# The feed-forward block's weights: high half times both halves of the operand in one matmul

**Trace summary.** The page is one execution under the profiler, slowest core; times in us unless marked ns, Lnnn a source line. Parts: engine busy times, 40 slices in busy tenths (PEclk is TensorE's granted clock), DMA queues, the critical chain, the costliest instruction groups (busy, mean ns, idle before and its releaser), DMA issues.

```text
span 1068.9 us, 17178 instructions
## 1 busy us (share of the span) xinstructions
PE 938.7 (88%) x7056; PEld 867.8 (81%) x7056; DVE 709.9 (66%) x1057; ACT 503.7 (47%) x725; POOL 42.5 (4%) x84
## 2 busy tenths in 40 slices
PE   5799698587799899897997898986989979999996
PEld 3588465457799899886997898986979979999996
DVE  3986647745955599977748796545458587566553
ACT  3634766667645554225334356446242445444441
POOL 0001000100000000100001200000000000000000
PEclk9799898798899899998999898997988989999998
DMA  9737756752456368874724954432334646666661
GB/s 378 287 103 222 243 171 227 254 193 82 119 178 195 140 182 289 286 248 141 275 94 180 356 177 121 132 118 60 99 99 123 177 156 202 189 180 181 194 201 57
DMA packets 57920, 195.27 MB, mean 183 GB/s; under 512 B 7921, under 2 KB 13169, under 8 KB 56434
## 3 DMA queue, kind: packets, MB, share of 16 engines
q1 hardware_dynamic: 46322, 152.23, 44.1%
q0 software_dynamic: 11520, 41.95, 11.5%
HBM read 188.44 MB, written 1.05 MB: 177 GB/s over the span
## 4 chain that ended last, share of the span: by engine, by line
PE 53%; DVE 19%; DMA 11%; ACT 7%; SPq 6%; issue 4%; DVEq 0%; ACTq 0%
PE ps L505 15%; PE ps L506 14%; PE ps L507 14%; SPq L407 6%; DVE w_lo L1230 5%; DMA raw<-in_stream 5%; DMA modw<-in_mod_w 4%; PE px L562 3%; ACT w_hi L866 2%; DMA m<-in_mod_w 2%; DVE modw L1264 2%; PE px L469 2%; DVE dump L1585 1%; DVE t L1250 1%; PE ps L573 1%
## 5 line engine op out<-in xcount | busy, mean ns | idle before, releaser
L1230 DVE TENSOR_TENSOR w_lo<-raw,w_hi 128x1024 fp32r<-128x1024 f32 x232 | 280.1, 1223 | 181.0 <-ACT w_hi L866 180.5
L866 ACT ACTIVATE w_hi<-raw 128x1024 fp32r<-128x1024 f32 x232 | 243.5, 1055 | 170.5 <-DMA raw<-in_stream 170.4
L505 PE MATMUL ps<-h_hi,w_hi 128*128 128x256 f32 (+1 forms) x928 | 280.3, 302 | 44.7 <-DVE w_lo L1230 29.6
L506 PE MATMUL ps<-h_lo,w_hi 128*128 128x256 f32 (+1 forms) x928 | 275.2, 297 | 0.0
L507 PE MATMUL ps<-h_hi,w_lo 128*128 128x256 f32 (+1 forms) x928 | 275.0, 296 | 0.0
L505 PEld LDWEIGHTS ps<-h_hi,w_hi 128*128 128x128 f32 x928 | 183.9, 198 | 54.8 <-DVE w_lo L1230 35.6
L506 PEld LDWEIGHTS ps<-h_lo,w_hi 128*128 128x128 f32 x928 | 184.0, 198 | 3.9 <-issue 1.2
L507 PEld LDWEIGHTS ps<-h_hi,w_lo 128*128 128x128 f32 x928 | 183.5, 198 | 2.6
L505 PE MATMUL ps<-h2o_hi,w_hi 128*128 128x256 f32 x352 | 107.0, 304 | 29.4 <-DVE w_lo L1230 13.0
L507 PE MATMUL ps<-h2o_hi,w_lo 128*128 128x256 f32 x352 | 104.1, 296 | 0.0
L506 PE MATMUL ps<-h2o_lo,w_hi 128*128 128x256 f32 x352 | 104.0, 296 | 0.0
(11 more groups left out here) (301 smaller groups left out, 1730.8 us busy)
## 6 DMA issues: line engine op xcount, KB each, us to landing
raw<-in_stream SPq DMA_DIRECT2D x252, 512.0 KB, 3.7
modw<-in_mod_w POOLq DMA_DIRECT2D x80, 512.0 KB, 6.0
m<-in_mod_w SPq DMA_DIRECT2D x8, 1024.0 KB, 16.2
shifts<-upad SPq DMA_DIRECT2D x128, 35.5 KB, 3.7
c_row<-in_c_rows SPq DMA_DIRECT2D x3, 512.0 KB, 6.5
ctxT<-in_ctxT SPq DMA_DIRECT2D x1, 1024.0 KB, 4.9
x<-in_xT SPq DMA_DIRECT2D x1, 1024.0 KB, 7.0
ctx2T<-in_ctx2T SPq DMA_DIRECT2D x1, 1024.0 KB, 6.8
```

Of the source, the lines that this page charges most:

```text
L505: pe.matmul(o, wh, hi, start=start, stop=False)
L506: pe.matmul(o, wh, lo, start=False, stop=False)
L866: act.activation(w_hi[split[0] % HI_RING][:], raw[n % RING][:], ACT.Copy).then_inc(w_hi_ready, 1)
L1230: v.tensor_tensor(w_lo[n % RING][:], raw[n % RING][:], w_hi[split[0] % HI_RING][:].bitcast(F32), ALU.subtract).then_inc(w_lo_ready, 1)
```

**Timings so far.**

| | us |
|---|---|
| median of 3 runs | 1072.86 |
| lowest, highest | 1071.97, 1073.68 |
| the profiled execution | 1070.74 |
| its span | 1068.9 |
| TensorE busy | 938.7 |
| VectorE busy | 709.9 |
| ScalarE busy | 503.7 |
| up projection, TensorE's first to last start | 862.2 to 992.8 |
| down projection | 992.8 to 1056.3 |

**Reference program.**

```python
def swiglu(h, w_up, w_down):
    a, b = jnp.split(h @ w_up, 2, axis=-1)
    return (jax.nn.silu(a) * b) @ w_down
...
        h2 = modulate_2(rmsnorm_2(x, g_ffn[l]), mod[:, 3, None], mod[:, 4, None])
        x = x + mod[:, 5, None] * swiglu(h2, w_up[l], w_down[l])
    return rmsnorm_2(x, g_final)
```

**Patch.** For each k TensorE now does two matmuls. The high half and the low half of the operand lie in one tensor, `h3` or `ffn`, and w_hi times both is one matmul of 512 columns into both halves of the bank; w_lo times the high half goes on top of the first 256 columns. The result is the sum of the bank's two halves. In the up stage ScalarE copies the second half of ua's bank into sa, VectorE adds the first half to it and frees the bank, and ScalarE applies Silu in place. For ub ScalarE copies the second half into ff and VectorE adds the first; then follow product, rounding and subtraction. In the down stage VectorE adds the second half times the gate to x in `dsum`, and the first half times the gate to that.

```diff
--- before.py
+++ after.py
@@ -285,11 +285,14 @@
 
         sq4 = at("sq4", W, [KT, T])
         t4 = at("t4", W + 8, [KT, T])
-        h3_hi, h3_lo = at("h3_hi", W + 16, [KT, T], F32R), at("h3_lo", W + 24, [KT, T], F32R)
-        ff_hi, ff_lo = at("ff_hi", W + 32, [FT, T], F32R), at("ff_lo", W + 54, [FT, T], F32R)
+        h3 = at("h3", W + 16, [2, KT, T], F32R)
+        h3_hi, h3_lo = h3[:, 0], h3[:, 1]
+        ffn = at("ffn", W + 32, [2, FT, T], F32R)
+        ff_hi, ff_lo = ffn[:, 0], ffn[:, 1]
         v4 = at("v4", W + 76, [2, T])
         sa = at("sa", W + 78, [4, T])
         ff = at("ff", W + 82, [4, T])
+        dsum = at("dsum", W + 86, [2, T])
         sq5 = at("sq5", W, [KT, T])
 
 
@@ -354,6 +357,7 @@
         dve_step = sem("dve_step")
         act_step = sem("act_step")
         out_done = sem("out_done")
+        up_lo, ua_silu = sem("up_lo"), sem("ua_silu")
 
         modA = [columns(KT), columns(KT)]
         modS = [columns(KT), columns(KT)]
@@ -837,16 +841,41 @@
             for t in range(1, KT):
                 thirds("wo", t, lambda k: m_hi[:, k, :], lambda k: m_lo[:, k, :])
             stats(px[0], lambda k: sq4[:, k, :], 6 * KT)
-            h3 = (lambda k: h3_hi[:, k, :], lambda k: h3_lo[:, k, :])
-            side_by_side([("ua", 0), ("ub", 0), ("ua", 1), ("ub", 1)], *h3, (h_ready, 3 * KT))
+            def two(o, wh, wl, halves_of, start, stop):
+
+                if start:
+                    pe.matmul(o[:, :], wh, halves_of, start=True, stop=False)
+                mm = pe.matmul(o[:, 0:T], wl, halves_of[:, 0], start=False, stop=False)
+                if not start:
+                    mm = pe.matmul(o[:, :], wh, halves_of, start=False, stop=stop)
+                return mm
+
+            first_up = [("ua", 0), ("ub", 0), ("ua", 1), ("ub", 1)]
+            for k in range(KT):
+                pe.wait_ge(h_ready, 3 * KT + k + 1)
+                for name, t in first_up:
+                    wh, wl = split_weights(name, t)
+                    o = bank_of(name, t) if k == 0 else psum_of(name, t)
+                    mm = two(o, wh[:, k, :], wl[:, k, :], h3[:, :, k, :], k == 0, k == KT - 1)
+                    if k == KT - 1:
+                        mm.then_inc(tile_done, 1)
             for t in range(2, FT):
-                thirds("ua", t, *h3)
-                thirds("ub", t, *h3)
+                for name in ("ua", "ub"):
+                    wh, wl = split_weights(name, t)
+                    o = bank_of(name, t)
+                    for k in range(KT):
+                        mm = two(o, wh[:, k, :], wl[:, k, :], h3[:, :, k, :], k == 0, k == KT - 1)
+                    mm.then_inc(tile_done, 1)
             for t in range(KT):
                 for n, name in enumerate(("d0", "d1", "d2")):
-                    thirds(name, t, lambda k: ff_hi[:, n * KT + k, :], lambda k: ff_lo[:, n * KT + k, :],
-                           tiles=min(KT, FT - n * KT), first=(n == 0), last=(n == 2),
-                           ready=(ff_ready, n * KT) if t == 0 else None)
+                    wh, wl = split_weights(name, t)
+                    o = psum_of(name, t) if n else bank_of(name, t)
+                    for k in range(min(KT, FT - n * KT)):
+                        if t == 0:
+                            pe.wait_ge(ff_ready, n * KT + k + 1)
+                        mm = two(o, wh[:, k, :], wl[:, k, :], ffn[:, :, n * KT + k, :], n == 0 and k == 0,
+                                 n * KT + k == FT - 1)
+                    mm.then_inc(tile_done, 1)
             stats(px[0], lambda k: sq5[:, k, :], 7 * KT)
 
 
@@ -1208,8 +1237,12 @@
             for t in range(FT):
                 done("ua", t)
                 if t >= 4:
-                    emptied(act, "ub", t - 4)
-                act.activation(sa[:, t % 4, :], psum_of("ua", t)[:, 0:T], ACT.Silu).then_inc(free_of("ua", t), 1)
+                    act.wait_ge(ff_ready, t - 3)
+                act.activation(sa[:, t % 4, :], psum_of("ua", t)[:, T:2 * T], ACT.Copy).then_inc(up_lo, 1)
+                emptied(act, "ua", t)
+                act.activation(sa[:, t % 4, :], sa[:, t % 4, :], ACT.Silu).then_inc(ua_silu, 1)
+                done("ub", t)
+                act.activation(ff[:, t % 4, :], psum_of("ub", t)[:, T:2 * T], ACT.Copy).then_inc(up_lo, 1)
             for t in range(KT):
                 done("d2", t)
                 squares("d0", t, sq5)
@@ -1895,17 +1928,29 @@
             S.do(tt_(gate3, mod[:, 9 * KT:10 * KT], col("b_mod_2", 5 * KT, KT), ALU.add))
             S.sync()
             for t in range(FT):
-                ahead("ua", t)
-                emptied(v, "ua", t)
+                done("ua", t)
+                a, b = psum_of("ua", t), psum_of("ub", t)
+                v.wait_ge(up_lo, 2 * t + 1)
+                tt_(sa[:, t % 4, :], a[:, 0:T], sa[:, t % 4, :], ALU.add).then_inc(free_of("ua", t), 1)
                 done("ub", t)
                 fr = ff[:, t % 4, :]
-                v.tensor_tensor(fr, psum_of("ub", t)[:, 0:T], sa[:, t % 4, :], ALU.mult).then_inc(free_of("ub", t), 1)
+                v.wait_ge(up_lo, 2 * t + 2)
+                tt_(fr, b[:, 0:T], fr, ALU.add).then_inc(free_of("ub", t), 1)
+                v.wait_ge(ua_silu, t + 1)
                 emptied(v, "ub", t)
+                S.do(tt_(fr, fr, sa[:, t % 4, :], ALU.mult))
+                S.sync()
                 S.do(v.tensor_copy(ff_hi[:, t, :], fr))
                 S.sync()
                 v.tensor_tensor(ff_lo[:, t, :], fr, ff_hi[:, t, :].bitcast(F32), ALU.subtract).then_inc(ff_ready, 1)
             for t in range(KT):
-                add_to_x("d2", t, gate3)
+                done("d2", t)
+                xt, d, o = x[:, t, :], dsum[:, t % 2, :], psum_of("d2", t)
+                S.do(v.scalar_tensor_tensor(out=d, in0=o[:, T:2 * T], scalar=gate3[:, t:t + 1], in1=xt, op0=ALU.mult,
+                                            op1=ALU.add))
+                S.sync()
+                v.scalar_tensor_tensor(out=xt, in0=o[:, 0:T], scalar=gate3[:, t:t + 1], in1=d, op0=ALU.mult,
+                                       op1=ALU.add).then_inc(free_of("d2", t), 1)
             rstd(10, px[0][:, 0:T], D, EPS, v4[:, 0, :], v4[:, 1, :], 11)
             for k in range(KT):
                 v.scalar_tensor_tensor(out=x[:, k, :], in0=x[:, k, :], scalar=col("g_final_2", k), in1=v4[:, 1, :],
```

**Forecast.** TensorE bounds the kernel before; after the change a VectorE-ScalarE ring bounds the up stage. Ring, start and wait cost 4.5 us, the down projection returns 2.0: 1072.86 + 2.5 = 1075.3 us, range 1069.0 to 1078.6.

**After the run.** Run time stayed within half a per cent, up by 0.35%.

| | median us | runs |
|---|---|---|
| before | 1071.17 | 12 |
| changed | 1074.69 | 12 |

The ratio is 1.0035 with a 95% interval of 1.0022 to 1.0049: 3.7 us slower (2.4 to 5.2); the medians differ by 3.5. The forecast was 2.5 us slower. It was stated from a median of 1072.86 for the kernel before; by the twelve runs that median is 1071.17, so the difference is what can be compared.

What follows compares the result with a forecast made beforehand.

Steps and rivals of the forecast that it cites:

- The ring: Up stage: VectorE's sums and ScalarE's Silu and high half wait on each other, 5.78 us per pair against TensorE's 5.55.
- wait for the last ff: Down stage, first output tile, before d2's last k: TensorE waits 2.5 to 2.8 us for VectorE, new with the change.
- The start: Start of up stage: ua 0's sum frees its bank late, TensorE idles 3.1 us, ub 2 starts 1.9 us later.
- 0.23 us of waiting per pair: Up stage: TensorE's slack per pair of tiles, 5.78 us of ring against 5.55 of its own work.
- A two costs 0.3466 us: Both projections: one 512-column and one 256-column matmul take 0.2267 + 0.1199 us, instead of 0.3597 for three of 256.
- rows 4: First projection in the trace before: threes all of 512 columns, 0.2267 us per matmul, taken for the mixed sequence.
- isolated gap: TensorE: skill's N/2.4 plus 2.5 ns per matmul would save only 1.3 us in all; forecast used about 13 ns.
- The wait keeps the clock: Down stage: the 2.5 to 2.8 us wait at d2 lies below idles of 3.50 and 4.09 us, so no clock loss.
- rival 3: Down stage: the wait at d2 costs TensorE's clock, six us at half clock cost 3 us; +5.5, 1078.4 us; 11%.
- The sum: Whole kernel: down projection gives back 2.0 us, ring, start and d2 wait take 4.5; +2.5, 1075.3 us.
- Rival 1: Up stage: the ring doesn't bind, TensorE remains the bound and the kernel is faster; -4.7 us, 1068.2; 12%.
- Rival 2: Down stage: two matmuls take no less than three, so nothing is given back; +4.5, 1077.4 us; 10%.

Runs made afterwards that it cites:

- first repetition: The changed kernel profiled again with nothing altered, to see the clock behind its two waits; 1079.06 us, one execution.
- second repetition: The changed kernel profiled once more, again with nothing altered; 1075.72 us, one execution.
- the version with both moves: Changed kernel with ub t+2's high half before the Silu and four modulation rows behind the sums for ua 0 to 3; 1066.53 us, 0.9951 to before.
- TensorE's part alone: Kernel before with only the 512 plus 256 matmuls per k, second halves never added, so the result is incomplete; 1066.76 us, ratio 0.9959.

**Why the prediction was right or wrong.**

- **What bounds the stage.** Right. The ring was to take 5.78 us; it took 5.78 in every kernel that kept it (5.82 on average with the modulation rows inside its first turns), and the runs that opened or lengthened it moved with it. That the sum met it to 0.01 us is partly luck: the sum for ua to the Silu was put at 0.51 and took 0.45, the sum for ub to the product was put at 0.45 and took 0.52, and the two misses cancel. The lag it leaves was to end in a wait for the last ff: right, the forecast for the last ff was 1004.95; the stage began 1.10 us later than before's, which makes it 1006.05, and the last subtraction ended at 1006.08.
- **The start.** The wait was forecast at 3.1 us and was 2.98 (by the forecast's own times, 876.0 and 879.36, it would be 3.4, which is what lies between the starts around the wait, 877.12 and 880.50); that it costs nothing in the end because the ring leaves TensorE slack also held: the clock fell there in the changed kernel and in its first repetition and not in the second, and each time the last ff came 142.7 us into the stage. The forecast's 0.23 us of waiting per pair was not to be seen where the clock had fallen, as TensorE was making up for it, until 964 us in the changed kernel; in the second repetition it is there throughout, as 0.20 to 0.27 us ahead of one weight load per pair, with 5.78 us from one to the next, and the profile puts it down to issue.
- **A two costs 0.3466 us.** Missed: 0.3514 on average. The step "the operand read in two halves of 256 is the shape of rows 4 already" took the sequence of one width for the mixed one. The price was met in some output tiles (0.347) and missed in the later ones (0.353); why is not shown. On 155 twos that is 0.7 us, on all 528 it makes the full saving 4.4 us instead of 6.9. The estimate from the isolated gap in the Trainium skill (TensorE: Matmul & The Clock Gate, "Back-to-back issue gap"), 1.3 us for the whole, is 3.1 us off on the other side; the trace agrees with neither.
- **The wait keeps the clock.** Missed in the profiled execution. This was rival 3, at 11%, argued from one wait of 3.50 us without a loss and one of 4.09 with one. The first of these was misread: the matmul at 505.59 does start at full clock, but within 1 us the clock falls there as well, and the granted clock is 0.50 from 506.5 to 509.5. In the trace of before, 1.4 us behind the resumption, the matmul is 0.41 us long, where 0.28 is the length at full clock:

```profile
507.03 0.41 PE L505 MATMUL ps<-y_hi,w_hi 128*128 128x256 f32 x1
```

So both rows spoke for a loss and none against, 11% was too low, and waits of 2.33 and 2.49 us lost the clock too. The 1.5 us it costs here is also half of the 3 us that rival 3 priced, since TensorE recovered after 2.9 us.
- **The sum.** Forecast +2.5, measured +3.7 (2.4 to 5.2). The two misses are worth 0.7 and, where the clock falls, 1.5 us; 2.5 plus these is 3.2 to 4.7, and the three profiled stages of the changed kernel are 3.4 to 4.9 above before's one. So the sign and the mechanism were right, and these two terms are enough to account for the distance.
- **The other rivals.** Rival 1 (TensorE stays the bound) did not happen here, but it is what the kernel does once the order is mended; its -4.7 us, less 2.3 for the real price of its 488 twos, would be -2.4, and the version with both moves reached -5.3 in the stage since the start was mended too. Rival 2 fell by the run with TensorE's part alone.

**What to carry to other kernels.**

Two engines under 80% busy can still pace a third when each waits for the other inside its own queue: add up the ring from start to start, hand-overs included, before trusting busy shares. When work is added to such queues, what must run ahead (here the high halves of coming weights) goes before the instruction that waits, not behind it; that move alone was worth 4.9 us of the stage, 3.8 by the medians, and turned a loss into a draw. A wait that costs nothing behind a slower bound comes back in full once that bound is gone, as the start did here. A saving on the bounding engine should be tried with the rest cut away, as a price, before the rest is designed around it.

**What the runs showed of the hardware that I had not expected.**

- A sequence of one matmul of 512 and one of 256 columns in float32r takes 0.347 us in some output tiles and 0.353 in others of the same execution, 0.351 on average, where 0.2267 and 0.1199 us, each measured in a sequence of its own width, add up to 0.347.
- Waits of TensorE of 2.3 to 3.1 us cost it the clock in some executions of one and the same kernel and not in others (2.33 and 2.49 did, 2.48 didn't; 2.98 did, 3.05 didn't), and the clock may fall only 0.5 to 1.4 us after it has resumed. The length of the first matmul therefore doesn't show whether the clock was lost; the granted clock of the microseconds behind it does. What decides it stays open.
- Executions of nearly the same code reach the same point anywhere within 8 us (857.7 to 865.9 us here), while the last 190 us repeat within about 1.5 us in the three profiled executions of the changed kernel. Where an edit touches one stage, its stage in a profile tells more than the difference of medians.
